# A two-layer diffusion step on one core: the recurrence's work is issued earlier and over a longer stretch, and 32 modulation tiles are issued before it

## The chip, the cores and the metric

The kernel runs on one core of one Trainium2 chip. The metric is the device time of one execution in microseconds (us), taken from runs on the chip; a profiled execution gives the trace. TensorE is PE in the rows (its weight loads are PEld), VectorE is DVE, ScalarE is ACT, GpSimd is POOL, and SyncE is SP, which issues the weight transfers.

## What is computed

Two trunk layers over 128 context tokens and 128 latent tokens. Layer 0 is attention, layer 1 a bidirectional gated recurrence; each is followed by a squared-ReLU MLP, and all are modulated by linear maps of the condition. Cut to what matters here:

```python
def adaln(cond, w, b):                       # w: 2048 x 12288 for each layer
    m = jax.nn.silu(cond) @ w + b
    return split(m, 6)                       # shift, scale, gate of mixer and of MLP

def rglru(x, w_a, b_a, w_x, b_x, lam, h0, reverse):      # 16 diagonal blocks of 128 x 128
    r = sigmoid(x_blocks @ w_a + b_a);  i = sigmoid(x_blocks @ w_x + b_x)
    log_a = -8 * r * softplus(-lam);    a = exp(log_a)
    b = sqrt(-expm1(2 * log_a)) * i * x              # h0 enters at the first token
    return scan(h[t] = a[t] * h[t-1] + b[t])

def rec_mixer(h, w_in, ...):                 # w_in: 2048 x 4096
    xr, g = split(h @ w_in, 2)
    xr = depthwise_conv(xr)
    y = (rglru(xr, forward) + rglru(xr, backward)) * gelu(g)
    return y @ w_out, ...

hp = rmsnorm(yp, g_pre) * (1 + scale) + shift
yp = yp + gate * rmsnorm(mixer(hp), g_post)           # then the same with ffn
```

## The kernel before

All weights come from memory once, in tiles of 512 x 512 numbers (1 MB, two transfers of 512 KB), through a ring of four buffers `raw` that SP fills in the order of one list. The list, `SECTIONS`, is written by hand as strings. **M** is a tile of a main matrix: ACT rounds each of its two halves to `w_hi` (line 972), DVE forms the rest `w_lo` (line 1273), and PE multiplies with both. `w_hi` and `w_lo` are rings of four halves, so ACT and DVE can be at most four halves ahead of PE. **A** is a tile of the modulation matrices `w_ada`: PE multiplies it as it lands (line 601, eight matmul records, four tiles to a modulation block into bank 4). Then DVE adds the bias (`ada_sum`, line 1330), PE turns or spreads the block (`ada_end`, lines 629 and 633), and DVE stores it (`ada_store`) as columns of shift and scale, or as a gate. `ADA` lists the 48 modulation blocks in order.

SP waits for a buffer to be free before it issues the next transfer, so an A tile's buffer comes free only when PE has multiplied it. Each engine runs its program in the order in which it is written; only semaphores join them.

The recurrent layer has three sections of 16 M tiles each. `rec_in_a` makes xr in four blocks of four tiles, `rec_in_b` makes g in four blocks, `rec_out` is the output projection. In the two `rec_in` sections the result of a block stands in banks 0 to 3 (feature major, one bank for each lane of 128 features). ACT copies one half of the sum out of a bank and DVE adds the other (`feature_out`, lines 1014 and 1307) lane by lane, and the next block's matmul into that lane waits for it. The last tile of a block is multiplied lane by lane, so PE wants both of its halves before it starts it.

After each xr block DVE runs the convolution (`convolve`, 16 operations, lines 1621 to 1632). The recurrence has 16 units, in four groups of four; a group's buffers are reused by the next. A unit is: PE gate matmuls into banks 6 and 7 (`rg_gates`, line 671), eight ACT functions (`rg_tanhs`, lines 1037 to 1041, which empty the banks), two DVE operations (`rg_drive`, lines 1647 and 1648), and, once ACT has taken one square root over the whole group (`rg_roots`, line 1048), DVE's `rg_scan` (lines 1655 to 1666, four scans among eight operations). The tanh of a group's first unit reuses what the scan of the last group's first unit has read.

I number the halves of the two `rec_in` sections 0 to 63, eight to a block: `rec_in_a` is 0 to 31, `rec_in_b` 32 to 63. Each engine does a step of the recurrence at a half's place in its own program: PE just before that half's matmuls, ACT and DVE just after they have split that half. Before the change the four groups lie in the four blocks of `rec_in_b`, gates at halves 0, 2, 3, 5 of a block, tanh at 2, 3, 5, 7, drive at 3, 4, 6, 7, root at 7, and the scans at 0, 1, 3, 5 of the next block; those of the last group lie in `rec_out`.

Of the kernel before, what the change touches and what calls it, by code (L numbers as in the profile page):

```python
# [67 lines left out]
class Tile4:  # L68
# [17 lines left out]
ADA += [(1, b, "gate") for b in range(8, 12)] + [(1, b, "cols") for b in range(12, 20)]  # L86
# [6 lines left out]
NORM_FILL = {"ff1_0": 20, "rec_in_a": 32, "ff1_1": 44}  # L93
# [60 lines left out]
def hybrid_step(nc, A, out):  # L154
# [19 lines left out]
    with ctx:  # L174
# [37 lines left out]
        small = sb("small", [P, 82])  # L212
        decay_cols = vec_a[:, 0:2 * KC]
# [193 lines left out]
        RG_GATES_AT, RG_TANHS_AT, RG_DRIVE_AT, RG_SCAN_AT = (0, 2, 3, 5), (2, 3, 5, 7), (3, 4, 6, 7), (0, 1, 3, 5)  # L407
# [69 lines left out]
        def _(pool):  # L477
# [79 lines left out]
            ada_loads_of("rec_in_a")  # L557

            def rg_loads(it):

                for j in range(4):
                    if 4 * it + j >= 2:
                        pool.wait_ge(gates_done, 4 * it + j - 1)
                    for k, name in enumerate(("w_rg_a", "w_rg_x")):
                        src = A[name][0, :, 4 * it + j:4 * it + j + 1, :, :].rearrange("d o k j -> k d (o j)")
                        pool.dma_start(w_rg[:, j % 2, 2 * k:2 * k + 2, :], src).then_inc(rg_landed[j % 2], 16)

            pool.wait_ge(xt_ready, 3 * KC // 2)
            for it in range(4):
                rg_loads(it)  # L570
                ada_loads(SEC["rec_in_b"][0].b + it)
            ada_loads_of("rec_out")
# [12 lines left out]
        def _(pe):  # L585
            ada_done = set()

            def ada_tile(T4):
# [71 lines left out]
            def rg_gates(it, j):  # L660
# [4 lines left out]
                if n == 0:  # L665
                    pe.wait_ge(ada_fin, ada_index(1, 11) + 1)
# [8 lines left out]
            def main_tile(T4):  # L675
# [13 lines left out]
                for q in range(2):  # L689
# [6 lines left out]
                    if s.out == "gr" and hh in RG_GATES_AT:  # L696
                        rg_gates(T4.blk, RG_GATES_AT.index(hh))
# [254 lines left out]
        def _(act):  # L952
# [301 lines left out]
        def _(dve):  # L1254
# [92 lines left out]
            def ada_store(b):  # L1347
                layer, col, kind = ADA[b]
                dve.wait_ge(ada_small, b + 1)
                if kind == "cols":  # L1350

                    at = (col - 12 if col >= 12 else col) * 4 * NG
                    flat = ada_cols[:, :, :, :].rearrange("p a c g -> p (a c g)")
                    V.tensor_copy(flat[:, at:at + 4 * NG], ps[4 if b in ATT_ADA else 5][:, 0:4 * NG]).then_inc(ada_fin, 1)
                else:
                    at = (col - 20 if col >= 20 else col - 8) * BLK
                    dve.wait_ge(gain_landed, 16 * (gates_to(b) + 1))
                    for g in range(NG):
                        e = V.tensor_tensor(gate[:, g, at:at + BLK], ps[5 + g][:, :], gain_rows[:, :], ALU.mult)
# [473 lines left out]
```

## Time and profile before

| | |
|---|---|
| median of 3 runs | 2457.79 us (2456.84 to 2460.09) |
| the profiled execution | 2454.71 us, its span 2452.9 us |
| PE busy / PE weight loads busy | 2352.4 us (96%) / 1833.3 us (75%) |
| DVE busy, ACT busy | 1418.5 us (58%), 1054.9 us (43%) |
| mean granted TensorE clock | 0.984 of full speed |
| memory read | 587.76 MB, 241 GB/s over the span |

A matmul record is longer than the distance to the next one, since matmuls overlap; the distance between starts is what a stream of them costs. Idle time of an engine counts where the chain of work that ends last passes through it.

### The profile page before, as it was taken

The numbers are of one execution on the slowest core, as the hardware profiler recorded it, in microseconds if no ns is written. First come the engines' busy times: TensorE is split into PE (matmuls) and PEld (weight loads), VectorE is DVE, ScalarE is ACT, GpSimd is POOL, SyncE is SP. The second block draws the span as 40 slices with busy tenths as digits, with TensorE's granted clock in tenths as the row PEclk, the third lists the DMA queues.
The fourth block names the chain that finished last, engine by engine and source line by source line (L and its number), as shares of the span: only waits on it lengthen the run. The fifth ranks groups of instructions, "written<-read, shape, count | busy, mean of one in ns | idle before, by whom it ended". The sixth has DMA issues, their size and how long they took to land.

```text
span 2452.9 us, 30503 instructions
## 1 busy us (share of the span) xinstructions
PE 2352.4 (96%) x12307; PEld 1833.3 (75%) x12307; DVE 1418.5 (58%) x1927; ACT 1054.9 (43%) x1404; POOL 82.0 (3%) x139
## 2 busy tenths in 40 slices
PE   6999978999999999999999999998999999999997
PEld 2766656678878887777776777666888888777886
DVE  3465743465555555556557768845655556555554
ACT  2433332343343444444444368633444444444543
POOL 2000000000000000000000011000000000000000
PEclk8999989999999999999999999999999999999999
DMA  8899875966777766676676877588766665766653
GB/s 303 308 340 334 312 271 193 353 212 242 249 255 258 257 211 237 201 257 230 205 248 240 309 245 253 199 309 287 246 182 189 188 184 178 257 209 219 205 191 108
DMA packets 305470, 593.21 MB, mean 242 GB/s; under 512 B 20369, under 2 KB 20625, under 8 KB 305073
## 3 DMA queue, kind: packets, MB, share of 16 engines
q1 hardware_dynamic: 299376, 576.90, 68.5%
q0 software_dynamic: 5952, 14.36, 1.9%
q8 instruction: 97, 1.59, 0.3%
q14 instruction: 45, 0.36, 0.0%
HBM read 587.76 MB, written 3.42 MB: 241 GB/s over the span
## 4 chain that ended last, share of the span: by engine, by line
PE 85%; DVE 5%; DMA 4%; ACT 3%; issue 2%; SPq 1%; POOL 0%; DVEq 0%; ACTq 0%; POOLq 0%
PE bank L654 22%; PE bank L644 14%; PE bank L645 13%; PE bank L646 13%; PE bank L656 11%; PE bank L601 5%; DVE w_lo L1273 2%; DMA raw<-in_w_ada 2%; PE bank L795 1%; DMA raw<-in_w_rec_out 1%; ACT w_hi L972 1%; PE bank L671 1%; DMA raw<-in_w_att_out 1%; PE bank L629 1%; PE bank L853 1%
## 5 line engine op out<-in xcount | busy, mean ns | idle before, releaser
L1273 DVE TENSOR_TENSOR w_lo<-raw,w_hi 128x1024 fp32r<-128x1024 f32 x712 | 861.4, 1222 | 548.6 <-ACT w_hi L972 542.4
L972 ACT ACTIVATE w_hi<-raw 128x1024 fp32r<-128x1024 f32 x712 | 744.5, 1055 | 804.8 <-PE bank L656 283.3
L654 PE MATMUL bank<-xt,w_hi 128*128 128x512 f32 x2560 | 912.5, 401 | 2.6 <-DVE w_lo L1273 1.6
L656 PE MATMUL bank<-xt,w_lo 128*128 128x256 f32 x2560 | 716.2, 280 | 0.0
L644 PE MATMUL bank<-w_hi,xt 128*128 128x512 f32 x1568 | 624.3, 398 | 31.6 <-DVE w_lo L1273 29.0
L645 PE MATMUL bank<-w_lo,xt 128*128 128x512 f32 x1568 | 614.8, 392 | 0.0
L646 PE MATMUL bank<-w_hi,xt 128*128 128x512 f32 x1568 | 614.0, 392 | 0.0
L654 PEld LDWEIGHTS bank<-xt,w_hi 128*128 128x128 f32 x2560 | 480.7, 188 | 156.5 <-issue 33.5
L656 PEld LDWEIGHTS bank<-xt,w_lo 128*128 128x128 f32 x2560 | 482.8, 189 | 0.4
L644 PEld LDWEIGHTS bank<-w_hi,xt 128*128 128x128 f32 x1568 | 296.5, 189 | 154.1 <-DVE w_lo L1273 46.3
L646 PEld LDWEIGHTS bank<-w_hi,xt 128*128 128x128 f32 x1568 | 296.8, 189 | 63.8
L645 PEld LDWEIGHTS bank<-w_lo,xt 128*128 128x128 f32 x1568 | 296.7, 189 | 59.4
L601 PE MATMUL bank<-raw,cond 128*32 128x512 f32 x1536 | 211.1, 613 | 18.7 <-DMA raw<-in_w_ada 17.4
L1271 DVE TENSOR_TENSOR xt<-R,xt 128x512 fp32r<-128x512 f32 x128 | 88.4, 691 | 173.2 <-ACT w_hi L972 173.1
L971 ACT ACTIVATE xt<-R 128x512 fp32r<-128x512 f32 x128 | 80.8, 631 | 188.2 <-PE bank L646 132.4
L1014 ACT ACTIVATE R<-bank 128x256 f32<-128x256 f32 x160 | 59.6, 383 | 133.4 <-PE bank L656 133.4
L601 PEld LDWEIGHTS bank<-raw,cond 128*32 128x32 f32 x1536 | 36.7, 109 | 102.0 <-issue 63.3
L1307 DVE TENSOR_TENSOR R<-bank,R 128x256 f32<-128x256 f32 x160 | 66.0, 422 | 55.6 <-ACT R L1014 54.4
L484 POOL DMA_DIRECT2D bias_rows<-in_b_ada x48 | 24.6, 513 | 1557.0 <-DVE ada_sum L1330 1557.0
L1330 DVE TENSOR_TENSOR ada_sum<-bank,bias_rows 128x512 f32<-128x512 f32 x48 | 33.0, 688 | 72.9 <-PE bank L601 72.6
L1310 DVE SCALAR_TENSOR_TENSOR R<-R 128x256 f32<-128x256 f32 x128 | 54.4, 425 | 4.4
L795 PE MATMUL bank<-R,x 128*128 128x128 f32 x192 | 32.5, 333 | 12.9 <-DVE R L1455 12.9
(183 smaller groups left out, 904.1 us busy)
## 6 DMA issues: line engine op xcount, KB each, us to landing
raw<-in_w_ff SPq DMA_DIRECT2D x512, 512.0 KB, 4.7
raw<-in_w_ada SPq DMA_DIRECT2D x384, 512.0 KB, 6.5
raw<-in_w_att_in SPq DMA_DIRECT2D x72, 512.0 KB, 5.4
raw<-in_w_rec_in SPq DMA_DIRECT2D x64, 512.0 KB, 6.3
raw<-in_w_att_out SPq DMA_DIRECT2D x32, 512.0 KB, 7.0
raw<-in_w_rec_out SPq DMA_DIRECT2D x32, 512.0 KB, 7.1
gain_rows<-in_g_post_mix POOLq DMA_DIRECT2D x8, 256.0 KB, 5.3
gain_rows<-in_g_post_ffn POOLq DMA_DIRECT2D x8, 256.0 KB, 5.1
```

The source lines that it names most:

```text
L601: mm = nc.tensor.matmul(ps[4][32 * j:32 * j + 32, :], cond[:, TILE * T4.a + j, :], raw[:, T4.p % NRAW, j, :], start=(T4.a == 0), stop=(T4. ...
L644: nc.tensor.matmul(o, hi, w_hi[:, h, k, :], start=(begin and k == 0), stop=False)
L645: nc.tensor.matmul(o, hi, w_lo[:, h, k, :], start=False, stop=False)
L646: mm = nc.tensor.matmul(o, lo, w_hi[:, h, k, :], start=False, stop=(end and k == 1))
L654: nc.tensor.matmul(ps[m][:, :], w_hi[:, h, k, m * P:(m + 1) * P], xt[:, c, :], start=(begin and k == 0), stop=False)
L656: mm = nc.tensor.matmul(ps[m][:, 0:NG * T], w_lo[:, h, k, m * P:(m + 1) * P], xt[:, c, 0:NG * T], start=False, stop=(end and k == 1))
L971: nc.scalar.activation(xt[:, c:c + 2, 0:NG * T], hidden[:, 2 * h:2 * h + 2, :], ACT.Copy)
L972: nc.scalar.activation(w_hi[:, n % NSPLIT, :, :], raw[:, T4.p % NRAW, 2 * q:2 * q + 2, :], ACT.Copy)\
L1014: nc.scalar.activation(dst, ps[m][:, NG * T:2 * NG * T].rearrange("p (o t) -> p o t", o=1), ACT.Copy)\
L1271: V.tensor_tensor(xt[:, c:c + 2, NG * T:2 * NG * T], hidden[:, 2 * h:2 * h + 2, :], xt[:, c:c + 2, 0:NG * T].bitcast(fp32), ALU.subtract)
L1273: V.tensor_tensor(w_lo[:, n % NSPLIT, :, :], raw[:, T4.p % NRAW, 2 * q:2 * q + 2, :], w_hi[:, n % NSPLIT, :, :].bitcast(fp32), ALU.subtrac ...
L1307: V.tensor_tensor(dst, ps[m][:, 0:NG * T], dst, ALU.add).then_inc(chunk_read, 1)
```

## The change

Five things are edited.

1. `SECTIONS`: the 16 A tiles of `rec_in_b` and the 16 of `rec_out` stand in `ff2_0`, the second MLP projection of layer 0, which then has 48 A tiles instead of 16. The order inside `att_out` changes too: twelve A tiles stand before the first M tile, where it was two.
2. `ADA`: layer 1's shift and scale of the MLP (eight column blocks) come before its mixer gates (four gate blocks). The gates, blocks 40 to 43 now, are still made in `rec_in_a`; the last two use banks 4 and 5 instead of 5 and 6 (`REC_ADA`). The columns go to `ada_last`, a buffer of the attention layer that is free by then.
3. The recurrence: the groups start at halves 12, 23, 34 and 45, eleven apart. Gates are at 0, 2, 5, 8 of a group, tanh two halves later, drive three halves later, the root at 10, the scans at 11, 12, 14, 16. The last scan stands at half 61, so none is left for `rec_out`.
4. The recurrence's weights are loaded by unit instead of by group, with the loads for blocks 42 and 43 among them on POOL's queue.
5. `split_early("att_out", ...)`: ACT and DVE split the first two M tiles of `att_out` inside the attention loop instead of before it.

```diff
-ADA += [(1, b, "gate") for b in range(8, 12)] + [(1, b, "cols") for b in range(12, 20)]
+ADA += [(1, b, "cols") for b in range(12, 20)] + [(1, b, "gate") for b in range(8, 12)]
+REC_ADA = (42, 43)
-NORM_FILL = {"ff1_0": 20, "rec_in_a": 32, "ff1_1": 44}
+NORM_FILL = {"ff1_0": 20, "rec_in_a": 40, "ff1_1": 44}
...
-    ("att_out", "att_out", "AAMAM" + "A" * 17 + "MMM" + "AAM" * 6 + "MMMMM"),
+    ("att_out", "att_out", "A" * 12 + "MAAM" + "A" * 6 + "MMM" + "AAM" * 6 + "MMMMM"),
     ("ff1_0", "ff1_0", "MAAAAMAAMAMAM" + "MMA" * 24 + "M" * 11),
-    ("ff2_0", "ff2_0", ("MMA" * 4 + "M" * 8) * 4),
+    ("ff2_0", "ff2_0", "AMAMAMM" * 14 + "AM" * 6 + "MM"),
     ("rec_in_a", "rec_in_a", "MAAAAMAAMAMAM" + "AM" * 8 + "MMM"),
-    ("rec_in_b", "rec_in_b", "AM" * 16),
-    ("rec_out", "rec_out", "MMMMAAMAAM" + "MAAMAAM" * 2 + "AAMAAM" + "MM"),
+    ("rec_in_b", "rec_in_b", "M" * 16),
+    ("rec_out", "rec_out", "M" * 16),
     ("ff1_1", "ff1_1", "MAAAAMAAMAMAM" + "M" * 59),
     ("ff2_1", "ff2_1", ("MMA" * 4 + "M" * 8) * 2 + "M" * 32),
...
-        RG_GATES_AT, RG_TANHS_AT, RG_DRIVE_AT, RG_SCAN_AT = (0, 2, 3, 5), (2, 3, 5, 7), (3, 4, 6, 7), (0, 1, 3, 5)
+        def rec_half(T4, q):
+            return 8 * (T4.s.col0 + T4.blk) + 2 * T4.t + q
+        RG_UNITS = [(it, j) for it in range(4) for j in range(4)]
+        RG_GATES_AT = {12 + 11 * it + (0, 2, 5, 8)[j]: (it, j) for it, j in RG_UNITS}
+        RG_TANHS_AT = {h + 2: unit for h, unit in RG_GATES_AT.items()}
+        RG_DRIVE_AT = {h + 3: unit for h, unit in RG_GATES_AT.items()}
+        RG_ROOTS_AT = {22 + 11 * it: it for it in range(4)}
+        RG_SCAN_AT = {23 + 11 * it + (0, 1, 3, 5)[j]: (it, j) for it, j in RG_UNITS}
...
-                if T4.a == 0 and T4.b - 1 in ATT_ADA:
+                if T4.a == 0 and T4.b - 1 in ATT_ADA + REC_ADA:
                     pe.wait_ge(ada_fin, T4.b)
                 elif T4.a == 0 and T4.b > 0:
                     pe.wait_ge(ada_freed, T4.b)
...
-                        mm = nc.tensor.matmul(ps[5 + g][:, :], sel_r[:, g:g + 1].broadcast_to([P, P]),
+                        mm = nc.tensor.matmul(ps[4 + g if b in REC_ADA else 5 + g][:, :], sel_r[:, g:g + 1].broadcast_to([P, P]),
...
                 if n == 0:
-                    pe.wait_ge(ada_fin, ada_index(1, 11) + 1)
+                    pe.wait_ge(ada_fin, REC_ADA[0])
...
+            for n in range(KC):
+                if n in (2, 4):
+                    ada_loads(REC_ADA[n // 2 - 1])
+                rg_loads(n)
...
+                        if s.out in ("xr", "gr"):
+                            h = rec_half(T4, q)
+                            if h in RG_SCAN_AT:
+                                rg_scan(*RG_SCAN_AT[h])
+                            if h in RG_DRIVE_AT:
+                                rg_drive(*RG_DRIVE_AT[h])
```

Three places show how the order of instructions moves.

PE in `rec_in_a`, behind the first tile of the third xr block, before: it spreads a gate block into banks 5 and 6 (L633) and goes on to the next modulation block's first A tile in bank 4 (L601).

```order
L633 MATMUL bank5<-ada_rows,sel_r 128x512 [waits ada_fin,ada_row]
L633 MATMUL bank6<-ada_rows,sel_r 128x512
L601 MATMUL bank4<-raw,cond 32x512 [waits ada_freed,raw_landed1_0]
L601 MATMUL bank4<-raw,cond 32x512
L601 MATMUL bank4<-raw,cond 32x512 [waits raw_landed1_1]
```

The same place in the change (block 42, then the first A tile of block 43; lines are 13 further down):

```order
L646 MATMUL bank4<-ada_rows,sel_r 128x512 [waits ada_fin,ada_row]
L646 MATMUL bank5<-ada_rows,sel_r 128x512
L614 MATMUL bank4<-raw,cond 32x512 [waits ada_fin,raw_landed1_0]
L614 MATMUL bank4<-raw,cond 32x512
L614 MATMUL bank4<-raw,cond 32x512 [waits raw_landed1_1]
```

The A tile's wait is for `ada_fin` (DVE has stored the block) where it was for `ada_freed` (DVE has summed it).

DVE behind the last taps of the last xr block's convolution (L1626, L1632), at halves 35 to 38 of the first block of `rec_in_b`, before: only drives (L1647, L1648) and splits (L1273) follow.

```order
L1626 SCALAR_TENSOR_TENSOR R<-R,vec_r 128x2x127 x3
L1632 SCALAR_TENSOR_TENSOR R<-R,vec_r 128x2x127 [waits conv_step]
L1632 SCALAR_TENSOR_TENSOR R<-R,vec_r 128x2x127 x3
L1647 SCALAR_TENSOR_TENSOR R<-R 128x512 [waits gates_read]
L1648 SCALAR_TENSOR_TENSOR R<-R 128x512 [waits drive_step]
L1273 TENSOR_TENSOR w_lo<-raw,w_hi 128x1024 [waits hi_ready,drive_step]
```

The same convolution in the change and what stands around it, from the drive of half 34 on (lines are 14 to 17 further down; L1672 is the first operation of a unit's scan):

```order
L1664 SCALAR_TENSOR_TENSOR R<-R 128x512 [waits gates_read]
L1665 SCALAR_TENSOR_TENSOR R<-R 128x512 [waits drive_step]
L1287 TENSOR_TENSOR w_lo<-raw,w_hi 128x1024 [waits hi_ready,drive_step]
L1638 TENSOR_SCALAR R<-R,vec_r 128x256 [waits chunk_read]
L1638 TENSOR_SCALAR R<-R,vec_r 128x256 x3
L1643 SCALAR_TENSOR_TENSOR R<-R,vec_r 128x2x126 [waits conv_step]
L1643 SCALAR_TENSOR_TENSOR R<-R,vec_r 128x2x126 x3
L1643 SCALAR_TENSOR_TENSOR R<-R,vec_r 128x2x127 [waits conv_step]
L1643 SCALAR_TENSOR_TENSOR R<-R,vec_r 128x2x127 x3
L1649 SCALAR_TENSOR_TENSOR R<-R,vec_r 128x2x127 [waits conv_step]
L1649 SCALAR_TENSOR_TENSOR R<-R,vec_r 128x2x127 x3
L1672 TENSOR_TENSOR R<-R 128x512 [waits roots_ready]
```

A drive and the split of half 35 now stand ahead of the convolution, and a scan of the second group directly behind it, ahead of the split of half 36.

SP at the start of `att_out`, before (a row is so many transfers of half a tile):

```order
L462 DMA raw<-in_w_att_in 128x2x512 x6
L462 DMA raw<-in_w_ada 128x2x512 x4
L462 DMA raw<-in_w_att_out 128x2x512 x2
L462 DMA raw<-in_w_ada 128x2x512 x2
L462 DMA raw<-in_w_att_out 128x2x512 x2
L462 DMA raw<-in_w_ada 128x2x512 x34
```

And in the change:

```order
L476 DMA raw<-in_w_att_in 128x2x512 x6
L476 DMA raw<-in_w_ada 128x2x512 x24
L476 DMA raw<-in_w_att_out 128x2x512 x2
L476 DMA raw<-in_w_ada 128x2x512 x4
L476 DMA raw<-in_w_att_out 128x2x512 x2
L476 DMA raw<-in_w_ada 128x2x512 x12
```

The first two M tiles move behind twelve and fourteen A tiles; the A tiles that attention multiplies third and fourth move up in the ring.

## Rows read from the trace of the kernel before

**Rows 1.** Busy time by stage: start:end, length, PE, PEld, DVE, ACT, POOL, clock, DMA.

```profile
923.30:1293.66 370.36, 370.09 (x1673) 290.82 (x1672) 210.54 (x224) 172.11 (x205) 4.84 (x9) 1.00 0.67 228
1312.05:1421.02 108.97, 107.77 (x636) 84.60 (x634) 82.61 (x139) 39.98 (x50) 5.58 (x9) 1.00 0.78 268
1421.02:1566.91 145.89, 140.22 (x793) 107.52 (x793) 114.47 (x205) 116.73 (x193) 22.47 (x33) 1.00 0.73 251
1566.91:1693.80 126.89, 114.96 (x556) 82.33 (x554) 67.16 (x100) 45.37 (x60) 3.14 (x6) 0.96 0.78 274
2081.20:2440.50 359.30, 359.03 (x1606) 289.48 (x1604) 204.69 (x212) 169.88 (x203) 1.63 (x3) 1.00 0.58 198
```

**Rows 2.** Timeline of PE in rec_in_b: two pairs of a main tile.

```profile
1565.85 0.40 PE L654 MATMUL bank<-xt,w_hi 128*128 128x512 f32 x1
1566.20 0.40 PE L654 MATMUL bank<-xt,w_hi 128*128 128x512 f32 x1
```

**Rows 3.** Timeline of PE in rec_in_b: one unit's gates and the matmul behind.

```profile
1467.29 1.99 PE L671 MATMUL bank<-R 128*128 128x256 f32 x8
1468.93 0.58 PE L654 MATMUL bank<-xt,w_hi 128*128 128x512 f32 x1
```

**Rows 4.** The chain that ended last, second to third block of rec_in_b.

```profile
1482.04 1.74 PE bank L671 x8
...
1483.80 0.48 ACT rpb L1037
...
1488.93 1.92 ACT R L1048
...
1491.83 1.23 DVE w_lo L1273
...
1495.76 1.14 DVE w_lo L1273
...
1497.38 0.47 PE bank L654
```

**Rows 5.** Timeline of DVE in rec_in_b: scan, split, drive of a unit.

```profile
1477.84 0.68 DVE L1655 TENSOR_TENSOR R<-R 128x512 f32<-128x512 f32 x1
...
1480.65 1.23 DVE L1273 TENSOR_TENSOR w_lo<-raw,w_hi 128x1024 fp32r<-128x1024 f32 x1
1481.79 0.68 DVE L1647 SCALAR_TENSOR_TENSOR R<-R 128x512 f32<-128x512 f32 x1
...
1483.23 1.23 DVE L1678 SCALAR_TENSOR_TENSOR R<-R 128x1024 f32<-128x1024 f32 x1
```

**Rows 6.** Timeline of DVE in rec_in_a: start of a convolution, store of a gate.

```profile
1373.18 1.38 DVE L1621 TENSOR_SCALAR R<-R,vec_r 128x256 f32<-128x256 f32 x4
...
1379.57 1.28 DVE L1359 TENSOR_TENSOR gate<-bank,gain_rows 128x512 f32<-128x512 f32 x2
```

**Rows 7.** Timeline of PE in rec_in_a: that gate's spread, the A tile behind.

```profile
1374.43 0.61 PE L633 MATMUL bank<-ada_rows,sel_r 128*128 128x512 f32 x2
1374.98 1.06 PE L601 MATMUL bank<-raw,cond 128*32 128x512 f32 x8
```

**Rows 8.** The chain that ended last, at the start of attention.

```profile
310.70 10.35 DMA raw<-in_w_ada
...
324.35 3.98 PE bank L853 x24
328.33 0.80 PE bank L629 x8
...
336.64 3.39 PE bank L853 x15
```

**Rows 9.** Timeline of PE at the start of rec_out.

```profile
1569.86 0.79 PE L644 MATMUL bank<-w_hi,xt 128*128 128x512 f32 x1 [2.00 <-DVE xt L1690]
1570.45 0.63 PE L645 MATMUL bank<-w_lo,xt 128*128 128x512 f32 x1
...
1576.18 0.39 PE L644 MATMUL bank<-w_hi,xt 128*128 128x512 f32 x1
```

More of the change, by code:

```diff
@@ L556, in _, with rg_loads @@
             norm_rsqrts(2)
[L557 to L566, printed above, removed]
+            def rg_loads(n):
+                if n >= 2:
+                    pool.wait_ge(gates_done, n - 1)
+                for k, name in enumerate(("w_rg_a", "w_rg_x")):
+                    src = A[name][0, :, n:n + 1, :, :].rearrange("d o k j -> k d (o j)")
+                    pool.dma_start(w_rg[:, n % 2, 2 * k:2 * k + 2, :], src).then_inc(rg_landed[n % 2], 16)
+            ada_loads(NORM_FILL["rec_in_a"] + 1)
             pool.wait_ge(xt_ready, 3 * KC // 2)
[L569 to L572, printed above, removed]
+            for n in range(KC):
+                if n in (2, 4):
+                    ada_loads(REC_ADA[n // 2 - 1])
+                rg_loads(n)
             ada_loads(NORM_FILL["ff1_1"])
@@ L695, in main_tile @@
                         pe.wait_ge(s_, base + hh // per + 1)
-                    if s.out == "gr" and hh in RG_GATES_AT:
-                        rg_gates(T4.blk, RG_GATES_AT.index(hh))
+                    if s.out in ("xr", "gr") and rec_half(T4, q) in RG_GATES_AT:
+                        rg_gates(*RG_GATES_AT[rec_half(T4, q)])
                     pe.wait_ge(lo_ready, h + 1)
@@ L1352, in ada_store @@
                     at = (col - 12 if col >= 12 else col) * 4 * NG
-                    flat = ada_cols[:, :, :, :].rearrange("p a c g -> p (a c g)")
+                    flat = rope_sin if layer == 1 and col >= 12 else ada_cols[:, :, :, :].rearrange("p a c g -> p (a c g)")
                     V.tensor_copy(flat[:, at:at + 4 * NG], ps[4 if b in ATT_ADA else 5][:, 0:4 * NG]).then_inc(ada_fin, 1)
@@ L1358, in ada_store @@
                     for g in range(NG):
-                        e = V.tensor_tensor(gate[:, g, at:at + BLK], ps[5 + g][:, :], gain_rows[:, :], ALU.mult)
+                        e = V.tensor_tensor(gate[:, g, at:at + BLK], ps[4 + g if b in REC_ADA else 5 + g][:, :], gain_rows[:, :], ALU.mult)
                     e.then_inc(ada_fin, 1)
@@ L1387, in section @@
                             convolve(ms[m - T4.t - 1].blk)
+                        if s.out in ("xr", "gr"):
+                            h = rec_half(T4, q)
+                            if h in RG_SCAN_AT:
+                                rg_scan(*RG_SCAN_AT[h])
+                            if h in RG_DRIVE_AT:
+                                rg_drive(*RG_DRIVE_AT[h])
                         if s.out == "gr":
-                            if T4.blk > 0 and hh in RG_SCAN_AT:
-                                rg_scan(T4.blk - 1, RG_SCAN_AT.index(hh))
-                            if hh in RG_DRIVE_AT:
-                                rg_drive(T4.blk, RG_DRIVE_AT.index(hh))
                             if T4.blk > 0 and hh == 3:
@@ L1458, in norm @@
             def norm(n, gain, ahead, h0):
+                cols = ada_last if n == 3 else ada_cols
                 dve.wait_ge(ada_fin, NORM_ADA[n])
-                steps(V.scalar_tensor_tensor(out=gs, in0=ada_cols[:, 1], scalar=1.0,
+                steps(V.scalar_tensor_tensor(out=gs, in0=cols[:, 1], scalar=1.0,
                                              in1=vec_a[:, gain:gain + KC].unsqueeze(2).broadcast_to([P, KC, NG]),
@@ L1756, in _ @@
             y_rest(0, 2)
[L1757 to L1759 removed]
+            split_early("rec_out", 2, 4)
             y_rest(2, 4)
[L1761 removed]
             gelu_arguments(3)
[L1763 to L1765 removed]
+            split_early("rec_out", 4, 6)
             y_rest(4, 6)
[L1767 to L1768 removed]
             outputs(3)
[L1770 removed]
+            split_early("rec_out", 6, 8)
             y_rest(6, 8)
```

30 lines of the change are left out of this document (10 added, 20 removed).

## The prediction, made before the changed kernel ran

> **What bounds the kernel now.** I read the busy time by stage first [rows 1]. In the two MLP projections `ff2_0` and `ff2_1` PE never waits (370.1 busy of 370.4 us, 359.0 of 359.3). Two stages with known contents give the two prices that matter. `ff2_1` has 64 M tiles, 8 A tiles and 2 gate blocks; `ff2_0` has 64, 16 and 4. The difference is 11.1 us for 8 A tiles and 2 spreads; at 0.55 us a spread [rows 7] an A tile costs **1.25 us** of PE, and an M tile (359.3 - 11.1) / 64 = **5.44 us**. A feature tile is 16 pairs at 0.35 us [rows 2], so 2.85 us a half and 5.7 a tile.
>
> `rec_in_b` is not such a stage, though PE seems 96% busy there too. Its contents are 16 tiles (91.2), 16 units' gates at 1.64 [rows 3] (26.2), 16 A tiles (16 to 20) and four block ends at 0.8 [rows 8]: 137 to 141 us, where it takes 145.9 [rows 1]. ACT is 80% and DVE 78% busy, each serving PE in a fixed order, and the chain shows what ends the waits [rows 4]: last gates of a group at 1482.04, ACT's eight functions from 1483.80, a table load, the root from 1488.93 to 1490.85, a split, DVE's `w_lo` at 1491.83, a scan, another `w_lo`, the bank's addition, and PE at last at 1497.38, 13.6 us after the gates ended at 1483.78. In that time PE had a half, an A tile, the block's last tile, a block end, an A tile and the next gates to do. So the A tiles there are partly cover for this chain. `rec_out` takes 126.9 us for 16 tiles (87), 16 A tiles and four ends (23): some 16 us are waits. In `rec_in_a` PE waits little (107.8 of 109.0).
>
> The PE column of rows 1 would make `rec_in_b` nearly as full as `ff2_1` (96 against 100%), so that every A tile taken out comes back as time. The Trainium skill (Perfetto Trace Analysis, Identifying the Most-Contended Engine) says that matmul busy time misleads and that weight-load busy time should be read; by that column `rec_in_b` stands at 74%, `ff2_1` at 81%. By the first reading the stage gives back 16 x 1.25 + 4 x 0.8 = 23 us, by the second less, since the stage has slack already. The sum below goes by neither column but by the queues.
>
> **The change, term by term.**
>
> *Into ff2_0: +47 us.* 32 A tiles at 1.25 and eight column ends at 0.80 are 40 + 6.4, 47 with the restart behind them. Nothing hides them, because PE has no idle time there. Their transfers fit: 112 MB in 417 us is 281 GB/s, and `rec_in_a`, which alternates A and M, runs with PE busy at 268, `rec_out` at 274 [rows 1]. Bounds: 40 if an A tile costs 1.0, 65 if each of 32 waits half a microsecond more.
>
> *Attention: -10 us.* The third and fourth A tiles wait for a transfer that lands at 321.05, 10.35 us after its issue [rows 8]; the scores start at 324.35, and the next scores at 336.64, paced by the softmax, not by transfers. With twelve A tiles first, both are in the ring before attention starts; the scores can start when the q and k copies are done, about 314. The same late transfer then feeds the sixth A tile, needed about 325 before the second scores, so it is hidden under the softmax. Bounds: -12, and -3 if the transfers behind it become the pace.
>
> *rec_in_a: +27 us.* Eight units' gates move in: 8 x 1.64 = 13.1. The rest are new waits. (a) The first A tile of block 43 now waits until DVE has stored block 42. DVE's store stands behind a convolution and ends at 1380.85 [rows 6]; PE multiplied this tile at 1374.98 [rows 7]. That is 5.9 us. Behind it PE's whole queue stands. (b) The first group's root and scans fall on halves 23 to 29, where DVE also has a 6.4 us convolution [rows 6], four additions (1.3) and a gate block. The step costs are: unit functions on ACT 3.8, load and root 3.2 [rows 4], scan 2.8, split 1.15, drive 1.45 [rows 5]. Walking the three queues in order gives PE waits of 1.3 (half 23, behind the root), 2.9 (half 24, whose bank is emptied behind two scans), 2.9 and 2.4 (halves 28, 29, behind convolution, store, scan and drive). Sum 15.4; 1.1 of waits there now go. 13.1 + 15.4 - 1.1 = 27.
>
> *rec_in_b: -7 us.* Tiles 91.2, eight units' gates 13.1, no A tiles: 104.3 if nothing waits. But DVE's own work there is 32 splits (36.8), 12 scans (33), 9 drives (13), a convolution (6.4), additions and gelu (16), 105 us, so it has no slack, and it must stop whenever ACT does. The second group shows how. Take 0 when PE ends the last xr tile. ACT copies its last lane only then (0.4), so the functions of the group's last unit end at 4.2, the root at 7.3 (loaded at once), the split of half 34 at 8.3, its `w_lo` at 9.5. PE has done halves 32, 33 and gates by 7.3: waits 2.2. DVE goes on with scan and drive (4.2) before the next split, 14.9; PE is there at 12.4: waits 2.5. Then convolution, scan and split (10.4), 25.2; PE, with half 35 and gates, is there at 19.4: waits 5.8. Sum 10.5. In the same way: 1.3 at halves 39 and 40; 1.7 at 45 and 7.2 at 46, where gates 45 and 47 are one half apart in PE's order while a table load, 3.8 us of functions, two scans and the gelu products lie between; 1.2 at 48, 1.2 at 51 to 53; 3.3 at 54, 3.6 at 56 (the block-end chain of rows 4 without its A tiles as cover), 4.7 at 62. Together 35, so 139 against 145.9.
>
> ACT's table load enters three of these waits. The row shows the root starting 5.13 us after the first function, of which 3.8 are functions and 1.28 the load [rows 4]; nothing else stands between. The Trainium skill (ScalarE: Activation LUTs, What ACT_TABLE_LOAD costs) puts a switch at 2.66 us, a load and a drain. By the page each exposed switch would wait 1.4 us longer, some 4 us over the three; the sum goes by the row.
>
> *rec_out: -34 us.* 16 x 5.44 = 87.0, the state transpose 0.4, a start of about 1.7 for the last block's additions, and 2.8 for a slow start as now [rows 9]: 92 against 126.9.
>
> *The clock: +8 us.* Before `rec_out` PE waits 2.00 us behind tiny matmuls, and its next 13 starts take 5.73 us from 1570.45 to 1576.18 [rows 9], 0.44 each against 0.227 (5.44 / 24): the lower of the two clock levels, 2.8 us lost. In `rec_in_b` no wait above 1.2 us stands now and the clock is 1.00 [rows 1]; I expect six or seven waits above 2.8 us. Where ACT or DVE is the pace the slow matmuls cost nothing, so I charge three of them: 3 x 2.8. Bounds 0 and 20.
>
> Sum: 47 - 10 + 27 - 7 - 34 + 8 = **+31 us**. The profiled execution took 2454.7 (span 2452.9), so 2486; the median of the runs is 3.1 higher, so 2489, and I say 2488. A difference below 0.2% (5 us) could not be told from no change.
>
> **The rivals.**
>
> *DVE and ACT keep up* (faster). All waits of the two `rec_in` stages are hidden by the four halves of lead: then `rec_in_a` costs 12, `rec_in_b` 104.6 (-41), and 47 - 10 + 12 - 41 - 34 = -26: about 2432. It decides from the point where the wait at half 36 is under 2 us. For it: DVE was only 78% busy there. Against it: DVE's 105 us of work equal PE's, and rows 4 show the order of queues making PE wait even with the cover. Half of it, waits of 25 instead of 50 and no clock loss, gives 31 - 25 - 8 = -2: no change, 2456.
>
> *Transfers bind in ff2_0* (slower still). An A tile's buffer is freed only by PE, so a pair of A and M is asked for about 12 us ahead; if 48 A tiles wait 0.4 us each (19) and the clock costs 15 instead of 8, it is 2488 + 26 = 2514. For it: attention's 10.35 us transfer [rows 8]. Against it: `rec_in_a` alternates the same way without such waits.
>
> *The reordered attention gives nothing*: the wait moves to the sixth A tile and stays; 2498.
>
> **How the numbers follow.** Forecast with its waits, 2470 to 2500: 0.57. Transfers or a heavier clock loss, above 2500: 0.12. Attention without gain is inside 2470 to 2505: 0.06. Half the waits hidden, 2452 to 2470: 0.12, of which 0.07 is within 5 us of no change. Keeping up, below 2452: 0.13. For 8 in 10 the range runs from 2452 to 2506; the forecast's own is 2470 to 2500. Faster 0.13, same 0.07, slower 0.80.
>
> **What would show it.** `ff2_0` from its first to its last tile about 417 us with PE busy throughout; `rec_in_a` 136; `rec_in_b` 139 with PE waiting on `w_lo` and on ACT's functions; `rec_out` 92; the second scores near 326. The A tile of block 43 should start right behind DVE's gate store, and half 36 right behind a convolution, a scan and a split. I am wrong if `rec_in_b` is near 110, if PE's wait at half 36 is under 2 us, or if `ff2_0` grows by much less than 47.

## The result and the profile after

The changed kernel takes 2484.22 us (median of 4 runs, 2478.35 to 2485.25) where the kernel before takes 2457.32 in the same runs: a ratio of 1.0109, 95% interval 1.0096 to 1.0122, so 27 us slower. The prediction said 2488 in a range of 2452 to 2506. The profiled execution took 2478.35 us; its span, 2476.6 us, is 23.7 us over that of the profiled one of before.

Busy time by stage in the changed kernel, from a stage's first M tile (or the end of the stage before) to the end of its last. The columns are start:end, length, PE, PEld, DVE, ACT, POOL with their instructions, granted clock, DMA share and GB/s; the rows are `ff2_0`, `rec_in_a`, `rec_in_b` and `rec_out`. (The expectations further down put the border between the two `rec_in` stages 2.8 us earlier, in the middle of the last xr tile; by it they take 138 and 144.5 us.)

```profile
912.88:1328.64 415.76, 414.82 (x1992) 301.49 (x1992) 214.50 (x237) 169.25 (x204) 8.86 (x17) 1.00 0.82 286
1346.07:1487.08 141.01, 126.38 (x700) 99.72 (x699) 102.52 (x186) 69.50 (x110) 16.99 (x25) 0.95 0.67 230
1487.08:1628.79 141.71, 118.12 (x576) 99.04 (x575) 103.69 (x187) 89.66 (x135) 9.57 (x14) 0.90 0.42 132
1628.79:1718.97 90.18, 88.19 (x391) 72.06 (x394) 52.70 (x55) 44.10 (x57) 0.56 (x1) 1.00 0.54 176
```

Against [rows 1]: `ff2_0` +45.4, still without a wait of PE; `rec_in_a` +32.0; `rec_in_b` -4.2, though 36 us of PE work left it (16 A tiles with their ends, 23, and eight units' gates, 13); `rec_out` -36.7. Attention, from the end of the last M tile before it to the first of `att_out`, took 64.5 us instead of 72.2. These sum to +28.8. The rest took 5.1 less in this execution: the start 2.1, `att_out` 1.6 and the norms ahead of `rec_in_a` and `ff1_1` 0.9 and 1.1 less, `ff1_0` 1.0 more, small differences elsewhere. That leaves 23.7.

The place in `rec_in_a` where PE spreads gate block 42 and takes the first A tile of block 43, in the timelines of PE and, below, of DVE (the square bracket is the idle time before, and what ended it).

```profile
1414.93 0.64 PE L646 MATMUL bank<-ada_rows,sel_r 128*128 128x512 f32 x2
1421.67 1.93 PE L614 MATMUL bank<-raw,cond 128*32 128x512 f32 x8 [6.11 <-DVE gate L1373]
...
1424.35 0.63 PE L667 MATMUL bank<-xt,w_hi 128*128 128x512 f32 x1
...
1424.99 0.63 PE L667 MATMUL bank<-xt,w_hi 128*128 128x512 f32 x1
...
1428.09 0.39 PE L667 MATMUL bank<-xt,w_hi 128*128 128x512 f32 x1
```

```profile
1413.86 1.38 DVE L1638 TENSOR_SCALAR R<-R,vec_r 128x256 f32<-128x256 f32 x4
...
1420.25 1.28 DVE L1373 TENSOR_TENSOR gate<-bank,gain_rows 128x512 f32<-128x512 f32 x2
```

The A tile starts right behind DVE's store, which stands behind the convolution, and PE stands idle for 6.11 us where [rows 7] had none. It pays for it twice: the tile takes 1.93 us instead of 1.06, and the pairs behind it start 0.64 us apart until 1428, then 0.35: the lower and the higher of the two clock levels.

Half 36 in the chain that ended last, and PE at the same place.

```profile
1501.93 1.30 DVE R L1638 x4
...
1506.65 1.66 DVE R L1649 x4
1508.31 0.61 DVE R L1672
1508.95 1.50 DVE R L1678 x4
1511.02 1.15 DVE w_lo L1287
1512.21 0.50 PE bank L667
```

```profile
1506.39 1.93 PE L684 MATMUL bank<-R 128*128 128x256 f32 x8
1512.21 0.50 PE L667 MATMUL bank<-xt,w_hi 128*128 128x512 f32 x1 [3.90 <-DVE w_lo L1287]
```

Convolution, scan, split, then PE: the order that the prediction named. PE waits 3.9 us there, not 5.8. Before it PE waited 2.33 us at half 34 and 2.22 at half 35, and the matmuls between ran partly at the lower clock level. From the start of the first of these waits, 1494.35, to half 36 at 1512.21 it is 17.9 us, for a tile and a unit's gates that the prediction priced at 5.7 and 1.64: 10.5 over, the sum that the prediction had, 8.5 of it as waits and 2.1 as slow matmuls.

ACT ahead of halves 45 and 46, where the prediction had waits of 1.7 and 7.2, the largest in `rec_in_b`: the last functions of the group's units, a table load, the root, and only then the splits. DVE's row shows who waits for them, and PE's rows how long: the first is half 45, the second the gates of half 47, which stand ahead of half 46.

```profile
1541.28 0.46 ACT L1054 ACTIVATE R<-bank,vec_r 128x256 f32<-128x256 f32 x1
1541.76 1.28 ACT L1061 ACT_TABLE_LOAD   x1
1543.05 1.91 ACT L1061 ACTIVATE R<-R 128x2048 f32<-128x2048 f32 x1
1544.87 2.94 ACT L985 ACTIVATE w_hi<-raw 128x1024 fp32r<-128x1024 f32 x3
```

```profile
1545.94 1.23 DVE L1287 TENSOR_TENSOR w_lo<-raw,w_hi 128x1024 fp32r<-128x1024 f32 x1 [7.86 <-ACT w_hi L985]
```

```profile
1547.22 0.64 PE L667 MATMUL bank<-xt,w_hi 128*128 128x512 f32 x1 [3.01 <-DVE w_lo L1287]
...
1555.20 1.19 PE L684 MATMUL bank<-R 128*128 128x256 f32 x2 [3.35 <-ACT R L1054]
```

From the start of the first wait, 1544.21, to half 46 at 1558.75 it is 14.5 us for a half and a unit's gates (4.5): 10.0 over, where the prediction had 8.9, but only 6.4 of it is waiting.

The start of `rec_out` has a wait as in [rows 9], but from the second on the starts behind it are 0.23 us apart.

```profile
1630.51 0.50 PE L657 MATMUL bank<-w_hi,xt 128*128 128x512 f32 x1 [1.72 <-DVE xt L1707]
1630.85 0.39 PE L658 MATMUL bank<-w_lo,xt 128*128 128x512 f32 x1
1631.07 0.39 PE L659 MATMUL bank<-w_hi,xt 128*128 128x512 f32 x1
```

### The profile page after: what moved, and what is told of

The parts are those of the page before. It is cut to its first block, busy times and chain, and to the rows that moved or that the text cites. A ratio compares the mean times of both kernels' runs of the same rounds, so it can differ in the third digit from the quotient of the medians.

```text
span 2476.6 us, 30503 instructions
## 1 busy us (share of the span) xinstructions
PE 2362.1 (95%) x12307; PEld 1837.2 (74%) x12307; DVE 1417.8 (57%) x1927; ACT 1053.6 (43%) x1404; POOL 82.0 (3%) x139
## 4 chain that ended last, share of the span: by engine, by line
PE 84%; DVE 6%; ACT 3%; DMA 3%; issue 2%; SPq 0%; POOL 0%; DVEq 0%; ACTq 0%; POOLq 0%
PE bank L667 22%; PE bank L657 14%; PE bank L659 14%; PE bank L658 14%; PE bank L669 11%; PE bank L614 6%; DVE w_lo L1287 2%; ACT w_hi L985 1%; PE bank L808 1%; DMA raw<-in_w_ada 1%; PE bank L642 1%; DMA raw<-in_w_att_out 1%; DVE R L1643 1%; DMA raw<-in_w_att_in 0%; DVE R L1678 0%
## 5 line engine op out<-in xcount | busy, mean ns | idle before, releaser
L667 PE MATMUL bank<-xt,w_hi 128*128 128x512 f32 x2560 | 923.6, 404 | 28.7 <-DVE w_lo L1287 22.4
L667 PEld LDWEIGHTS bank<-xt,w_hi 128*128 128x128 f32 x2560 | 487.2, 190 | 178.8 <-DVE w_lo L1287 37.3
L669 PEld LDWEIGHTS bank<-xt,w_lo 128*128 128x128 f32 x2560 | 489.7, 191 | 0.3
L1010 ACT ACTIVATE bank<-bank 128x512 f32<-128x512 f32 x32 | 18.6, 582 | 57.7 <-PE bank L659 57.3
```

The costliest lines, as they stand in the source:

```text
L667: nc.tensor.matmul(ps[m][:, :], w_hi[:, h, k, m * P:(m + 1) * P], xt[:, c, :], start=(begin and k == 0), stop=False)
L669: mm = nc.tensor.matmul(ps[m][:, 0:NG * T], w_lo[:, h, k, m * P:(m + 1) * P], xt[:, c, 0:NG * T], start=False, stop=(end and k == 1))
```

## The experiments

Two theories are tested throughout. **Cover**: the A tiles in `rec_in_b` stood in waits that ACT and DVE make, so there they cost little, and in `ff2_0`, where PE never waits, each costs its 1.25 us. **Price**: an A tile costs the same wherever it stands, and the early schedule alone makes the loss. Stage lengths below are those of each run's profiled execution.

### Attention's order alone: att_only

```diff
-    ("att_out", "att_out", "AAMAM" + "A" * 17 + "MMM" + ...
+    ("att_out", "att_out", "A" * 12 + "MAAM" + "A" * 6 + "MMM" + ...
...
-            split_early("att_out", 0, 2)
...
+                    split_early("att_out", 2 * i, 2 * i + 2)
```

> The kernel before with only the attention part of the change: twelve A tiles first in att_out, and its first two M tiles split inside the attention loop. In the changed kernel the stretch from the last M tile of att_in_3 to the first of att_out took 64.5 us where it was 72.3, and att_out 1.6 less. My theory: this gain is the order's own, so alone it gives the same 8 to 10 us: ratio 0.996, about 2448, all later stages as before. Rival (the gain is given back, because A tiles that stood behind the first M tiles are now asked for earlier and att_out's M tiles later): ratio 0.999 to 1.000, att_out longer by what attention gains.

Ratio 0.9963, interval 0.9949 to 0.9977: 9 us faster, as my theory had it. Attention took 64.8 us instead of 72.2, and `att_out`'s M tiles 124.7 (before 124.4): nothing is given back. This part of the change is a gain by itself.

### The 32 A tiles alone: tiles_only

```diff
-    ("ff2_0", "ff2_0", ("MMA" * 4 + "M" * 8) * 4),
+    ("ff2_0", "ff2_0", "AMAMAMM" * 14 + "AM" * 6 + "MM"),
-    ("rec_in_b", "rec_in_b", "AM" * 16),
-    ("rec_out", "rec_out", "MMMMAAMAAM" + ...
+    ("rec_in_b", "rec_in_b", "M" * 16),
+    ("rec_out", "rec_out", "M" * 16),
```

> The kernel before with only the 32 A tiles moved from rec_in_b and rec_out into ff2_0 (columns before gates, as the change needs it); the recurrence and attention stay as before. Both theories: ff2_0 about 415 (+45), rec_in_a about 109. Theory 'cover' (mine): where A tiles stand in rec_in_b and rec_out they fill waits of PE, so taking them out gives less than their price: rec_in_b 91.2 + 26.2 for tiles and gates, plus the 6 us of waits of now, plus up to 4.5 us for each block end that loses its four A tiles, 128 to 138 where it was 145.9; rec_out about 100 where it was 126.9; sum +45 -12 -27 = +6, ratio 1.001 to 1.005. Theory 'price' (rival): an A tile costs its 1.25 us wherever it stands and the loss of the changed kernel is the early schedule alone: rec_in_b 122.7, rec_out 100 or less, sum -5, ratio 0.998 or lower.

Ratio 1.0039, interval 1.0027 to 1.0051: 9.6 us slower. Its stages, in the order of those above:

```profile
926.62:1341.74 415.12, 414.78 (x1992) 301.45 (x1992) 214.03 (x237) 169.28 (x204) 8.85 (x17) 1.00 0.82 287
1359.17:1470.57 111.40, 109.17 (x636) 86.12 (x635) 82.51 (x140) 40.09 (x51) 5.60 (x9) 0.98 0.78 271
1470.57:1609.81 139.24, 122.53 (x641) 104.18 (x639) 112.03 (x198) 116.98 (x193) 20.87 (x30) 0.98 0.44 143
1609.81:1707.19 97.38, 91.71 (x390) 73.98 (x394) 63.90 (x91) 45.04 (x58) 0.56 (x1) 0.96 0.53 174
```

`ff2_0` pays 44.8. `rec_in_b` gives back 6.7 for 23 us of PE work taken out, and its DVE and ACT are as busy as before. `rec_out` gives back 29.5, more than the price of its 16 tiles. So the move of the tiles is two moves: out of `rec_out` it gains, out of `rec_in_b` it loses. Cover holds for `rec_in_b`.

### The early recurrence alone: rec_only

```diff
-REC_ADA = (42, 43)
+REC_ADA = (34, 35)
...
-    ("rec_in_b", "rec_in_b", "M" * 16),
-    ("rec_out", "rec_out", "M" * 16),
+    ("rec_in_b", "rec_in_b", "AM" * 16),
+    ("rec_out", "rec_out", "MMMMAAMAAM" + ...
```

(against the changed kernel; `ff2_0`, `ADA` and `att_out` are as before)

> The changed kernel with its early recurrence, but with the 32 A tiles where they stood before (16 in rec_in_b, 16 in rec_out) and the old attention order. Both theories: rec_in_a as in the changed kernel, 138 (+29), with the 6 us wait of the last gate block's first A tile; ff2_0 370; rec_out without scans, 112 to 117 where it was 126.9. They differ in rec_in_b, which takes 144.5 in the changed kernel, 40 of it waits and slow matmuls. 'Cover' (mine): the 16 A tiles and their ends, 23 us of PE work, go into those waits for the greater part: 145 to 155, total +18 to +28, ratio 1.007 to 1.011. 'Price': they come on top, 167, total +38, ratio 1.015 or more.

Ratio 1.0094, interval 1.0080 to 1.0107: 23 us slower. Its `rec_in_a`, `rec_in_b`, `rec_out`:

```profile
1314.84:1455.54 140.70, 126.98 (x703) 100.09 (x705) 102.38 (x185) 69.10 (x109) 17.54 (x26) 0.95 0.65 223
1455.54:1602.00 146.46, 132.70 (x732) 100.84 (x731) 106.61 (x194) 90.02 (x135) 10.61 (x16) 0.94 0.68 234
1602.00:1720.41 118.41, 110.86 (x559) 80.33 (x561) 55.09 (x64) 44.12 (x57) 3.14 (x6) 0.99 0.84 297
```

`rec_in_b` with its 16 A tiles is 146.5, the changed kernel's without them 141.7: 23 us of work for 4.8. The price theory wanted 167. And the early schedule is the larger loss: beside tiles_only, which has the tiles in the same places, the changed kernel has +29.6 in `rec_in_a`, +2.5 in `rec_in_b` although 13 us of gates left it, and -7.2 in `rec_out`: +24.9.

### More work for PE: fill

```diff
+                    if name == "rec_in_b":
+                        pe.wait_ge(ada_fin, REC_ADA[1] + 1)
+                        for _ in range(5):
+                            nc.tensor.matmul(ps[4][:, :], xt[:, 0, 0:P], xt[:, 0, :], start=True, stop=True)
                     main_tile(T4)
```

> The changed kernel with extra work on PE in rec_in_b: ahead of each of its 16 tiles five matmuls of 128x512 into the free bank 4, of numbers that nobody uses, about 1.1 us a tile and 18 us in all, no transfer and no work on another engine. 'Cover' theory (DVE and ACT pace rec_in_b, PE waits there anyway): the stage, 143.6 from first to first tile, grows by 0 to 6, ratio 1.011 to 1.013. 'Price' theory (PE's own work and its slow matmuls set the time): +18, ratio 1.018. A third, 'clock' (the waits themselves are cheap, the slow matmuls after them are not, and filler that keeps PE busy keeps its clock up): the stage gets shorter by 3 us or more with a granted clock above 0.97 where it was 0.91, ratio 1.0095 or less.

Ratio 1.0118, interval 1.0102 to 1.0134, against the changed kernel's 1.0109. `rec_in_b`:

```profile
1489.98:1632.43 142.45, 128.24 (x656) 108.39 (x655) 103.82 (x187) 89.68 (x135) 9.54 (x14) 0.96 0.43 132
```

16 times five matmuls of 0.23 us, 18 us of PE work, lengthen the stage by 0.7 us. Price falls: the extra work does not come on top. The clock theory falls too in the form that it had: the granted clock rose from 0.90 to 0.96, and the stage did not get shorter. But the run does not show that slow matmuls are free here. PE's idle time went from 23.6 to 14.2 us, and what its busy time has above tiles, gates and filler from 13.8 to 5.5: the filler took the place of waits and of slow matmuls by about equal parts. In the changed kernel the chain that ended last passes through slow matmuls in this stage, some 5 us of them; a stretch of it, with a pair at the lower level and a matmul at the higher:

```profile
1602.30 0.43 PE bank L667
1602.72 0.21 PE bank L669
...
1605.88 0.23 PE bank L667
```

What the clock costs in `rec_in_b`, between nothing and these 5 us, stays open. The Trainium skill (Perfetto Trace Analysis, Identifying the Most-Contended Engine) judges TensorE's headroom by MFU and by the busy share of weight loads, not by that of matmuls. The two shares are 70% and 83% in the changed kernel's row; 18 us of filler fit under either (43 and 24 us are left), so this run does not decide between them.

### Less work for DVE and for ACT: light_scan, no_table

```diff
-                scan_steps(V.tensor_tensor(drive[:, j], drive[:, j], root[:, j], ALU.mult))
...
-                        e = V.tensor_tensor_scan(h, a, b, h0, ALU.mult, ALU.add)
-                scan_steps(e)
+                        if d == g:
+                            scan_steps(V.tensor_tensor_scan(h, a, b, h0, ALU.mult, ALU.add))
```

> The changed kernel with three of the six large operations of each scan left out on DVE (the first product and two of the four scans, so half of the recurrence is not computed): 1.45 us less DVE work for each of 16 units, 6 us in rec_in_a and 17 in rec_in_b. My theory (DVE's scans stand in the waits at halves 24, 29, 35, 36 and 46, ACT's functions and the root in the others): rec_in_b 6 to 12 us shorter than 144.5, rec_in_a 2 to 4 shorter than 138, ratio about 1.006. Rival (ACT alone paces both stages): less than 3 us, 1.010. Rival (DVE alone is the pace): the whole 23 us, ratio 1.002.

```diff
-                nc.scalar.activation(flat, flat, ACT.Sqrt).then_inc(roots_ready, 1)
+                nc.scalar.activation(flat, flat, ACT.Square).then_inc(roots_ready, 1)
```

> The changed kernel with the square root over each group replaced by a square on ACT (so the root of the recurrence is left out). The square needs no table load, so eight loads of 1.28 us leave ACT, two at each group, and the function itself stays. My theory: ACT's load ahead of the root and the one behind it stand in the waits at halves 23, 34, 45 and 56, so each group's wait is shorter by 1.3 to 2.6 us: 5 to 10 us in the two rec_in stages together, ratio about 1.008 against before where the changed kernel is 1.011. Rival (DVE is the pace, ACT's loads lie beside its work): under 2 us, 1.010 or more.

light_scan: 1.0038, interval 1.0025 to 1.0052. no_table: 1.0085, interval 1.0071 to 1.0098. `rec_in_a` and `rec_in_b` of light_scan, then of no_table:

```profile
1355.66:1492.32 136.66, 125.41 (x700) 98.94 (x699) 97.54 (x174) 69.62 (x110) 16.97 (x25) 0.96 0.69 237
1492.32:1621.60 129.28, 113.99 (x576) 96.08 (x575) 88.70 (x151) 89.52 (x135) 9.55 (x14) 0.93 0.43 145
```

```profile
1350.90:1487.92 137.02, 125.07 (x700) 98.89 (x699) 102.64 (x186) 67.14 (x108) 16.96 (x25) 0.96 0.69 235
1487.92:1627.55 139.63, 115.65 (x577) 96.82 (x575) 103.78 (x187) 81.83 (x129) 9.56 (x14) 0.91 0.40 135
```

DVE's busy time fell by 5 and 15 us, and the stages by 4.4 and 12.4: a little more than I expected. Eight loads (10.2 us of ACT) gave 6.1: the two in `rec_in_a` 4.0, more than their own 2.6, the six in `rec_in_b` 2.1 of 7.7. The total of no_table is some 6 us under the changed kernel's, and the two intervals just touch. Neither engine alone is the pace, DVE is most of it: its scans come back at 84% of their busy time, ACT's loads at 60%, and in `rec_in_b` at 27%.

### One wait: store_first

```diff
-                        if ... == "feature" and hh == 3:
+                        if ... == "feature" and hh == (4 if ms[m - T4.t - 1].blk == 1 else 3):
                             convolve(ms[m - T4.t - 1].blk)
```

> The changed kernel with one edit: DVE does the convolution of the second xr block one half later, so that its store of gate block 42 stands ahead of it and not behind it. In the changed kernel the first A tile of block 43 starts 6.1 us late, right behind that store. My theory: that wait is the convolution's, and moved behind the store the convolution is hidden by the four halves of lead, so the wait falls to about 1 us and the total by 5 us against the changed kernel: ratio 1.009 against before. Rival (DVE is the pace in rec_in_a, so the 6.4 us only move): PE waits as long one or two halves later, at halves 21 to 23, and the total stays within 1.5 us of the changed kernel, ratio 1.0105 to 1.012.

Ratio 1.0087, interval 1.0071 to 1.0103. The A tile of block 43, and `rec_in_a`:

```profile
1417.34 0.61 PE L646 MATMUL bank<-ada_rows,sel_r 128*128 128x512 f32 x2
1419.43 1.06 PE L614 MATMUL bank<-raw,cond 128*32 128x512 f32 x8 [1.47 <-DVE gate L1373]
```

```profile
1349.85:1484.20 134.35, 124.98 (x700) 99.21 (x699) 103.05 (x186) 69.64 (x110) 16.95 (x25) 0.97 0.70 241
```

The wait falls from 6.11 to 1.47, and `rec_in_a` by 6.7: 4.6 of this wait, 1.4 of PE's busy time (the tile takes 1.06 us again, not 1.93), 0.6 of other waits. PE's idle time in the whole stage falls from 14.6 to 9.4, so the wait isn't moved to later halves: in `rec_in_a` it was the order's. In the total the gain is 5 us, and the intervals of the two kernels overlap at their edges (1.0103 and 1.0096), so this reading rests on the profiles.

### Better orders: out_tiles, shift4_out, shift5_out

out_tiles is att_only with only `rec_out`'s A tiles moved.

```diff
-    ("ff2_0", "ff2_0", ("MMA" * 4 + "M" * 8) * 4),
+    ("ff2_0", "ff2_0", "AMAMAMM" * 10 + "AM" * 2 + "M" * 22),
     ("rec_in_b", "rec_in_b", "AM" * 16),
-    ("rec_out", "rec_out", "MMMMAAMAAM" + ...
+    ("rec_out", "rec_out", "M" * 16),
```

> The kernel before with the new attention order and with the 16 A tiles of rec_out moved into ff2_0; those of rec_in_b and the recurrence stay. With all 32 moved, rec_out shrank from 126.9 to 95 us (first to last M tile) and rec_in_b only from 145.9 to 139. 'Cover' theory: rec_in_b's tiles stay as cover, 145.9; ff2_0 +23; rec_out 95 to 97; sum 23 - 31 = -8 beside the 9 of attention: ratio 0.993, about 2439. Rival (an A tile costs about the same in ff2_0 and rec_out, and the 32 us that rec_out lost came from the rec_in_b tiles as well): ratio 0.996 as with the attention order alone.

Ratio 0.9930, interval 0.9916 to 0.9943: 2442.17 us, the fastest version here, 17 us under the kernel before. Its `ff2_0`, `rec_in_b` and `rec_out`:

```profile
916.85:1309.23 392.38, 392.11 (x1832) 296.10 (x1832) 212.13 (x229) 170.02 (x204) 6.83 (x13) 1.00 0.75 260
...
1438.25:1584.19 145.94, 140.25 (x795) 107.62 (x795) 114.68 (x205) 116.81 (x193) 22.46 (x33) 1.00 0.73 251
1584.19:1682.24 98.05, 91.56 (x399) 73.70 (x401) 64.63 (x92) 45.13 (x59) 1.13 (x2) 0.98 0.55 183
```

+22 in `ff2_0`, nothing in `rec_in_b`, -28.8 in `rec_out`.

shift4_out starts the recurrence only four halves earlier, with the old distances.

```diff
+            return {28 + 8 * it + ((last if it == 3 else None) or at)[j]: (it, j) ...
+        RG_GATES_AT, RG_TANHS_AT, RG_DRIVE_AT = spread((0, 2, 3, 5)), spread((2, 3, 5, 7)), spread((3, 4, 6, 7))
+        RG_ROOTS_AT = {35 + 8 * it: it for it in range(4)}
+        RG_SCAN_AT = spread((8, 9, 11, 13), (8, 9, 10, 11))
```

> The run out_tiles with the recurrence's groups begun four halves earlier, still eight halves apart (at halves 28, 36, 44 and 52, where the changed kernel has 12, 23, 34 and 45), and the last group's scans at halves 60 to 63, so none is left for rec_out. 'Cover' theory: in rec_in_a only three units' gates come in (4.9 us) and no scan falls there, in rec_in_b the same leave; the scans of the last group leave rec_out, which loses 3 to 7 us of waits: ratio 0.990 to 0.992, slightly better than out_tiles. Rival (beginning early costs in itself, since a group's root and scans then stand beside the convolutions of the third and fourth xr block and the additions at a block's end): rec_in_a and rec_in_b together 8 us longer or more, ratio 0.996.

It fell: 1.0012, interval 0.9998 to 1.0025, with `rec_in_b` at 159.7. PE ahead of a block's last tile:

```profile
1517.23 1.99 PE L680 MATMUL bank<-R 128*128 128x256 f32 x8
1523.21 2.79 PE L680 MATMUL bank<-R 128*128 128x256 f32 x8 [3.99 <-ACT R L1050]
```

Halves 2 and 3 of a group have become the two halves of the tile that is multiplied lane by lane, and PE does both units' gates ahead of it: the second waits 3.99 us for ACT to read the banks of the first. This happens four times, once in `rec_in_a` and three times in `rec_in_b`, 3.98 or 3.99 us each: 15.9 of the 20 us that it lost against out_tiles.

```diff
-            return {28 + 8 * it + ...
+            return {27 + 8 * it + ...
-        ... = spread((0, 2, 3, 5)), spread((2, 3, 5, 7)), spread((3, 4, 6, 7))
+        ... = spread((0, 2, 4, 6)), spread((2, 4, 6, 8)), spread((3, 5, 7, 9))
...
```

> The run out_tiles with the recurrence's groups begun at halves 27, 35, 43 and 51 and gates at 0, 2, 4, 6 of a group, so that no two units' gates fall on the two halves of a block's last tile. In shift4_out they did (halves 30 and 31 and every eighth after): PE did both units' gates in a row ahead of the lane-by-lane tile, and the second waited for ACT to empty the banks of the first, 8 to 9 us for gates that cost 3.3, four times. If that pairing is what shift4_out lost: about 20 us come back, 2442 to 2447, ratio 0.993 to 0.995, no better than out_tiles by more than 0.2% since three units' gates move from one stage to the other and rec_out gains 6 us that scans at halves 60 to 63 cost again. If beginning early costs in itself, whatever the places: 2455 or more, ratio 0.998 or more.

0.9972, interval 0.9960 to 0.9983: half of what shift4_out had lost against out_tiles came back, 10 us, less than I expected. The gates still wait for ACT at four places, 1.21, 2.92, 1.00 and 1.01 us: 9.8 less than the four waits of shift4_out. `rec_in_b` is 149.7, 3.8 above out_tiles, though 4.9 us of gates have left it. One wait stands for most of that, at its last tile:

```profile
1586.93 1.06 PE L610 MATMUL bank<-raw,cond 128*32 128x512 f32 x8
1594.14 0.77 PE L663 MATMUL bank<-xt,w_hi 128*128 128x512 f32 x1 [6.14 <-DVE w_lo L1283]
```

DVE has the last group's scans at halves 60 to 62 and the gelu products ahead of that split. The same wait, 6.09 us, stands in shift4_out. `rec_in_a` is 120.9, 9.8 above out_tiles: 4.9 of gates, and 3.3 more of idle time, nearly all at one place, where gates wait 3.55 us for DVE's store of a gate. (`att_out` took 131 us in this profile, 123 in that of out_tiles; nothing in the edit touches it, and I leave it open.) An early start costs here too, for the greater part by single waits that can be named; no run has taken these away.

## Why the prediction was right

**ff2_0.** +47 forecast, 45.4 measured, PE busy throughout: the prices of 1.25 and 0.80 hold, and the transfers kept up at 286 GB/s. The rival in which they bind is out.

**Attention.** -10 forecast, -7.7 in the profile, and 9 us in att_only's timed runs. The second scores came at 328.43, not 326: 8.2 us before [rows 8], of which 2.1 because attention began earlier.

**rec_in_a.** 136 forecast, 141.0 measured. The waits came where they were forecast: 6.1 for block 43 (forecast 5.9), 0.9 ahead of half 23's tile (1.3), 2.7 at half 24 (2.9), 2.9 at half 28 (2.9). At half 29 PE waited 0.7 instead of 2.4, but half 28 before it took 4.6 us instead of 2.85, so the same time went as slow matmuls. One wait was not forecast, 1.5 at half 16. PE stood idle for 14.6 us in all. What is above the forecast is slow matmuls: busy time is 126.4, where 107.8 of before and 13.1 of gates are 120.9. The prediction had them in its clock term.

**rec_in_b.** 139 forecast, 141.7 measured, against 105 if DVE and ACT had kept up. Tiles and gates are 104.3; the 37.4 above them are 23.6 of idle time and 13.8 of slow matmuls. The prediction had 35, all as waits. The mechanism is the one it named, PE behind DVE's and ACT's queues (light_scan, fill), but single waits were forecast too long (7.2 ahead of half 46, 4.7 at half 62, where 3.35 and 2.0 were measured), and slow matmuls made up for it. In the two places followed above the time that PE lost came out as forecast, part of it as slow matmuls ahead of a shorter wait.

**rec_out.** 92 forecast, 90.2 measured; the wait at its start was 1.72 as expected, the slow start of 2.8 us did not come. Of the 16 us that the prediction took for waits in this stage before, PE's idle time is 11.9 [rows 1]; the rest is matmuls above their price.

**The clock: +8.** This term is not confirmed as it was put. In `rec_in_b`, where I looked for it, there are 13.8 us of slow matmuls; with the idle time they make 37.4, where I had charged 35 for waits alone, so most of what they took stands in place of waits. What they cost on top, none to some 5 us, is open (fill). In `rec_out` there were none, though the prediction had put 2.8 into that stage's sum. In `rec_in_a` there are 5.5 us, and the stage is 5 us over its forecast. The three stages were forecast at -6 with this term and came out at -8.9. That the sum is so close is partly luck: `rec_in_a` came out 5 above its forecast, `rec_in_b` 2.7 above and `rec_out` 1.8 below, against the 8 of the clock.

The cause is settled by the parts: tiles alone +9.6, the early recurrence alone +23, attention alone -9, sum +24, all together +27 with an uncertainty of some 3 each. The fourth edit, loading the recurrence's weights by unit, went with the early recurrence and was not run alone; in the changed kernel no wait of PE above 0.1 us in the two `rec_in` stages ends with a transfer.

## What to carry to other kernels

Work that moves out of a stage is worth what the stage gives back, not what it costs where it lands: before moving filler, ask which engine paces the stage, and put dummy work on the other one to find out, reading its idle time and its slow matmuls apart. Work on a second and third engine that is "spread out" can be late wherever it stands ahead of the operation that the first one needs next; look at what stands just ahead of each split, store and bank release in the queue, not at the busy shares. And a move that helps in one stage and hurts in another should be cut in two: here half of it, with the order that helped by itself, beat both kernels.

## What the runs showed that I had not expected

16 A tiles out of `rec_out` returned 29.5 us, more than the 23 that they and their ends cost in `ff2_0`; in rec_only, where no scan falls into `rec_out`, they still cost 28 (118.4 against the changed kernel's 90.2) at 297 GB/s. PE's idle time there is 7.6 us against 2.0, so 5.6 of the 28 are waits.

A wait of 6.11 us was followed by some 6 us of starts at the lower clock level; one of 1.47 and one of 1.72 us by none. In [rows 9] a wait of 2.00 us behind tiny matmuls was. Behind the wait of 3.90 us at half 36 the starts before 1513.41 came at the higher level, those from there to 1516.8 at the lower. What the slow starts cost is shown only in part: with the wait ahead of block 43 gone, 1.4 us of PE's busy time in `rec_in_a` went too; for `rec_in_b`, at a granted clock of 0.90, it is open.

The table load ahead of the root took 1.28 us, and the root began 0.01 us behind it; taking eight loads away gave 6.1 us, less than the 10.2 us that they took. The Trainium skill (ScalarE: Activation LUTs, What ACT_TABLE_LOAD costs) counts 2.66 us for a switch; no row here shows the part beyond the load.
